# Dividing the weighted sum of v rows between TensorE and VectorE by the stage of the work beside it

### Which function is being tuned?

```python
def block(args):                       # 128 tokens at a time
    hx, ex, gx = args
    ue = u[ex]
    act = gelu(einsum('btd,bthkd->bthk', hx, ue))
    ve = v[ex]
    return einsum('bthk,bthkd->btd', gx * act, ve)
```

### What does the change do?

A function of the slot now says which rows VectorE adds; the ranks that the semaphores count follow from it, and nothing else changes. Item 1 gives VectorE 32 of its 64 rows, items 14 and 15 give it 16 each, the last 16 slots of a group's last item give it 4, and all other slots three in eight. That makes 362 rows of 1,024 on VectorE, where there were 256.

```diff
-DS = 3
+def on_dve(s):
+    n, k = divmod(s, SLOTS)
+    if n == 1:
+        return k % 4 >= 2
+    if n >= ITEMS - 2 or k >= SLOTS - 16 and n == last(GROUP_OF[n]):
+        return k % 4 == 3
+    return k % 8 in (3, 6, 7)
+
+DVE_ROWS = [0]
+for _s in range(TOTAL):
+    DVE_ROWS.append(DVE_ROWS[-1] + on_dve(_s))
+
+def dve_rank(s):
+    return DVE_ROWS[s]
+
 def pe_rank(s):
-    return s // 4 * 3 + min(s % 4, 3)
+    return s - DVE_ROWS[s]
+
+def last_on_pe(n):
+    return max(k for k in range(SLOTS) if not on_dve(SLOTS * n + k))
...
-                    if old % 4 == DS:
-                        pool.wait_ge(s_vdve, old // 4 + 1)
+                    if on_dve(old):
+                        pool.wait_ge(s_vdve, dve_rank(old) + 1)
...
-                s = 4 * q + DS
                 xo = XB[:, n % 4, :]
                 dve.wait_ge(s_wgt, q + 1)
-                dve.wait_ge(s_land[s % RING], 16 * (s // RING + 1))
-                if q:
-                    dve.wait_ge(s_vdve, q)
-                stt(out=xo, in0=ring[:, s % RING, D:2 * D], scalar=wgt[:, k + DS:k + DS + 1], in1=xo,
-                    op0=ALU.mult, op1=ALU.add).then_inc(s_vdve, 1)
+                for s in range(4 * q, 4 * q + 4):
+                    if not on_dve(s):
+                        continue
+                    dve.wait_ge(s_land[s % RING], 16 * (s // RING + 1))
+                    if dve_rank(s):
+                        dve.wait_ge(s_vdve, dve_rank(s))
+                    c = s % SLOTS
+                    stt(out=xo, in0=ring[:, s % RING, D:2 * D], scalar=wgt[:, c:c + 1], in1=xo,
+                        op0=ALU.mult, op1=ALU.add).then_inc(s_vdve, 1)
...
                         for j in range(3):
-                            r = 3 * q + j
+                            if on_dve(4 * q + j):
+                                continue
+                            r = pe_rank(4 * q + j)
...
                     if s % 4 == 2:
-                        add_row(4 * q + 2)
+                        if not on_dve(4 * q + 2):
+                            add_row(4 * q + 2)
```

More of the change, by code:

```diff
@@ L640, in finish @@
                 dve.wait_ge(s_vused, pe_rank(SLOTS * (n + 1)))
-                dve.wait_ge(s_vdve, SLOTS // 4 * (n + 1))
+                dve.wait_ge(s_vdve, dve_rank(SLOTS * (n + 1)))
                 tt(xo, xo, acc[:, :], ALU.add).then_inc(s_xo, 1)
@@ L1162, in add_row @@
                                    ring[:, s % RING, D + j * 512:D + (j + 1) * 512], start=(k == 0),
-                                   stop=(k == SLOTS - 2))
+                                   stop=(k == last_on_pe(n)))
                 mm.then_inc(s_vused, 1)
```

### What did one profiled run look like?

How to read it: one execution, slowest core, us unless ns; L and a number is a source line. 1 busy time by engine, 2 the same in 40 slices (tenths; PEclk the granted TensorE clock), 3 DMA queues, 4 the chain that set the end, 5 groups by cost and what they waited for, 6 DMA issues and landing times.

```text
span 3768.4 us, 33881 instructions
## 1 busy us (share of the span) xinstructions
PE 3079.2 (82%) x11216; PEld 1944.1 (52%) x11216; DVE 2541.8 (67%) x5477; ACT 1058.6 (28%) x2116; POOL 1223.4 (32%) x1039
## 2 busy tenths in 40 slices
PE   8587688689896989969887898969899698985766
PEld 7454465456463755636454564637556374552222
DVE  2565554676758767687667767587666876679665
ACT  2131232222522324222331224223242223422111
POOL 0132112123433334233343334323343233433443
PEclk9798899889998999989899899989999798997888
DMA  5498767498998999989998989979898898888998
GB/s 237 197 408 331 272 252 285 161 392 340 379 373 319 371 359 337 349 323 385 359 389 334 365 346 415 377 313 366 355 356 341 321 387 327 335 340 331 421 418 345
DMA packets 181036, 1282.43 MB, mean 340 GB/s; under 512 B 21120, under 2 KB 21376, under 8 KB 27904
## 3 DMA queue, kind: packets, MB, share of 16 engines
q0 software_dynamic: 147456, 1073.81, 72.3%
q1 hardware_dynamic: 31104, 198.07, 13.3%
q10 hardware_dynamic: 2304, 8.39, 0.5%
HBM read 1271.80 MB, written 8.39 MB: 340 GB/s over the span
## 4 chain that ended last, share of the span: by engine, by line
PE 60%; DVE 16%; DMA 11%; issue 6%; ACT 6%; POOL 1%; ACTq 0%; DVEq 0%; POOLq 0%
PE acc L1161 26%; DMA ring<-in_peer,idx 10%; PE pD L937 8%; PE pA L1126 6%; PE pA L1103 6%; DVE ring L660 4%; PE pC L937 3%; PE pD L944 3%; ACT L680 2%; PE pC L944 1%; DVE ar L611 1%; PE pB L1139 1%; PE pA L1055 1%; DVE ar L526 1%; ACT ar L809 1%
## 5 line engine op out<-in xcount | busy, mean ns | idle before, releaser
L362 POOL DMA_INDIRECT ring<-in_peer,idx x1024 | 1221.0, 1192 | 2518.7 <-PE acc L1161 2144.3
L1161 PE MATMUL acc<-ring,diag 128*128 128x512 f32 x3072 | 1562.4, 658 | 420.7 <-ACT diag L897 384.2
L660 DVE CUSTOM_DVE_ANT_0 ring<-ring,H 128x1024 f32<-128x1024 f32 x1024 | 1232.0, 1222 | 321.8 <-DMA ring<-in_peer,idx 312.7
L1161 PEld LDWEIGHTS acc<-ring,diag 128*128 128x128 f32 x3072 | 629.2, 211 | 1170.1 <-issue 675.3
L888 ACT ACTIVATE gel<-dots 128x4 f32<-128x4 f32 x256 | 52.5, 205 | 1291.5 <-DVE dots L660 1290.4
L680 ACT ACT_TABLE_LOAD x296 | 379.8, 1283 | 13.2 <-POOL maskn L350 3.2
L937 PE MATMUL pD<-hTx,wst 128*128 128x256 f32 (+1 forms) x1536 | 355.4, 389 | 30.0 <-ACT kT L716 19.3
L937 PEld LDWEIGHTS pD<-hTx,wst 128*128 128x128 f32 x1536 | 294.9, 203 | 102.6 <-issue 26.5
L897 ACT ACTIVATE diag<-ident,wgt 128x128 f32<-128x128 f32 x768 | 251.2, 392 | 312.9 <-DVE wgt L628 312.6
L635 DVE SCALAR_TENSOR_TENSOR XB<-ring,wgt,XB 128x1024 f32<-128x1024 f32 x256 | 329.0, 1285 | 9.1
L1126 PE MATMUL pA<-hTx,wst 128*128 128x256 f32 (+1 forms) x1024 | 215.3, 366 | 0.0
(11 more groups left out here) (186 smaller groups left out, 2671.3 us busy)
## 6 DMA issues: line engine op xcount, KB each, us to landing
wst<-in_w_all SPq DMA_DIRECT2D x152, 1024.0 KB, 8.9
ring<-in_w_all SPq DMA_DIRECT2D x19, 1024.0 KB, 14.6
ring<-in_peer,idx POOLq DMA_INDIRECT x1024, 9.3
ar<-in_x SPq DMA_DIRECT2D x8, 512.0 KB, 3.6
XB<-in_x SPq DMA_DIRECT2D x8, 512.0 KB, 7.9
stream<-XB ACTq DMA_DIRECT2D x8, 512.0 KB, 5.8
ar<-stream SPq DMA_DIRECT2D x8, 512.0 KB, 3.6
XB<-stream SPq DMA_DIRECT2D x8, 512.0 KB, 9.1
```

The lines of the kernel that those rows point to most:

```text
L362: pool.indirect_dma_start(ring[:, s % RING, :], None, peer[:, :], bass.IndirectOffsetOnAxis(idx[:, n % 4, k:k + 1], 0)).then_inc(s_land[s ...
L660: dve.tensor_tensor_reduce(u, u, H[:, n % 3, :], 1.0, 0.0, ALU.mult, ALU.add, dots[:, k:k + 1]).then_inc(s_dot, 1)
L1161: mm = pe.matmul(acc[:, j * 512:(j + 1) * 512], diag[:, r % RD, :], ring[:, s % RING, D + j * 512:D + (j + 1) * 512], start=(k == 0), stop ...
```

### What were the times without the change?

| what | value |
|---|---|
| time, median of 3 runs | 3771.11 us (3760.96 to 3772.7) |
| profiled execution | 3770.22 us, span 3768.4 us |
| busy, share of the span | PE 3079.2 us (82%), DVE 2541.8 (67%), ACT 1058.6 (28%), POOL 1223.4 (32%) |
| mean granted clock of TensorE | 0.904 |
| DMA | 1282.43 MB, mean 340 GB/s; the gather queue 1073.81 MB, 72.3% of 16 engines' span |
| chain that ended last, by engine | PE 60%, DVE 16%, DMA 11%, issue 6%, ACT 6% |
| chain, by line | PE acc L1161 26%, DMA ring<-in_peer,idx 10%, DVE ring L660 4% |
| idle of POOL before its gathers (L362) | 2518.7 us, of which 2144.3 until PE acc L1161 |
| idle of DVE before its dot products (L660) | 321.8 us, of which 312.7 until the gather landed |

### What did the forecast say?

TensorE was taken as the fuller engine except beside routing, with the gather limiting the pairs' gain. 8 us for each of six pairs, 14 in item 1 and 3 in item 0 gave 65 us: 3706 us, range 3645 to 3772.

### Did it help?

Run time went down by 1.0%.

The changed kernel takes 3735.31 us (median of 6 runs, 3721.51 to 3740.21), against 3771.9 us before (6 runs): 36.6 us less, a ratio of 0.990 with a 95% interval of 0.988 to 0.992. The profiled execution took 3733.51 us, with a span of 3731.7 us.

What follows compares the result with a forecast made beforehand.

Steps and rivals of the forecast that it cites:

- TensorE is the fuller engine there, and VectorE has room: In a pair's projections: TensorE busy 274.31 of 300 us, VectorE 214.33, rising to near 232 and still not the fuller.
- TensorE loses at least 182 us of work: Over all 106 moved rows: at 1.72 us each, TensorE is relieved of at least 182 us.
- The term of 14 us for item 1: In item 1: 16 moved rows save 14 us, with the DMA share at 0.74 but the front having its own chain.
- The 8 us for a pair: In each of six pairs: 14 moved rows shorten the time by 8 us, 48 us in all.
- The cap: In a pair's projections: the 300 us stretch can shrink by about 11 us before the gather binds it.
- The 3 us for item 0: In item 0: 6 moved rows save 3 us.
- The way to the other side: VectorE's added rows delay dot products and front, TensorE's clock drops, half of 136 us lands: near 3830 us; slower, chance 0.16.

Runs made afterwards that it cites:

- 36 rows of the pairs: Against the kernel before, three in eight rows on VectorE only in slots 16-47 of a pair's first item, 16-31 of its second: 3755.17 us, ratio 0.9972.
- the other 70: The changed kernel with a quarter again in slots 16-47 of a pair's first item and 16-31 of its second: 3758.59 us, ratio 0.997 to before.

### Why was the prediction right in its direction and wrong in item 1?

The prediction gave 3706 us, 65 us less than before, with a range of 3645 to 3772. Measured were 3735.3 us, 36.6 us less (ratio 0.990, interval 0.988 to 0.992): the direction and the range hold, the size is a little over half. The range ran up to no gain at all, so that it held says little.

**The main cause of the measured outcome** is TensorE's relief in the six pairs, worth a third of what the moved matmuls cost. 106 rows at 1.72 us (full clock) are 182 us. With TensorE relieved and VectorE multiplying only 4 of 1,024 columns of the moved rows, so that the output lacks them, the kernel was 58.4 us faster. With VectorE's cost alone, TensorE keeping its rows, it was 10.6 us slower. Together they gave 36.6 us, of which the pairs' slots show 34.0 us in the two traces (2666.9 to 2632.9 us). With item 1 put back to a quarter on VectorE, 84 of the 90 rows still moved lie in the pairs, and that kernel was 29.7 us faster than the one before (ratio 0.9937); with item 1 alone changed, the time stayed.

**"TensorE is the fuller engine there, and VectorE has room" held.** In a pair's projections VectorE was forecast to stand near 232 of 300 us, below TensorE; measured were 230.2, and TensorE at 261.9. 136 us of VectorE's work went in; alone, 130 us of it cost 10.6 us, and 21.8 us by the difference between the changed kernel and the one without most of that cost (58.4 - 36.6; the two intervals overlap by a hair, 0.9813 to 0.9886 and 0.988 to 0.992).

**"TensorE loses at least 182 us of work" failed.** Its busy time fell by 130.5 us, from 3079.2 to 2948.7, and only 36.7 us of that left the span: its idle time rose by 93.8 us. The price of a row was right (1.72 us at full clock in the changed kernel too); what the sum left out is that the work which stays gets slower and waits more. A row's matmul took 678 ns on average instead of 658, and all other matmuls of TensorE 1612.8 us instead of 1591.4 (the union of their records). In a pair of items 14 moved rows were priced at 24 us: TensorE's busy time fell by 18.5 us (380.3 to 361.9 us, averaged over six pairs), 12.8 us of that became idle time (64.1 to 77.0), and 5.7 us left the pair. So more was lost to waiting than to slower work. VectorE's load is not the main reason: with most of its cost left out, TensorE's idle time was still 773.9 us, 84.7 more than before. The three of TensorE's waits that grew most, together by 54.9 us, first before and then after, with the total in us, the number of waits and the longest: the rows for their diagonals, the transposes of the SSD scan's output for ScalarE, and those of the attention weights for VectorE:

```profile
PE acc L1161 <- ACT diag L897: 384.2, 118, 14.5
...
PE pC L1041 <- ACT ar L793: 36.6, 8, 5.7
...
PE pB L1072 <- DVE ar L530: 23.1, 19, 4.5
```

```profile
PE acc L1186 <- ACT diag L922: 409.9, 116, 16.5
...
PE pC L1066 <- ACT ar L816: 49.0, 8, 7.4
PE pB L1097 <- DVE ar L550: 39.9, 23, 3.3
```

The mean granted clock of the profiled execution falls with the number of rows that TensorE keeps, over kernels that differ only in how the rows are divided and what VectorE does with them:

| rows on TensorE | mean granted clock | what was moved |
|---|---|---|
| 768 | 0.904 | nothing |
| 768 | 0.904 | nothing; VectorE's cost added |
| 752 | 0.901 | item 1 |
| 732 | 0.896 | 36 rows of the pairs |
| 698 | 0.891 | the other 70 |
| 678 | 0.890 | all but item 1's |
| 662 | 0.890 | all, hardly any cost on VectorE |
| 662 | 0.885 | all |

The last two have the same rows on TensorE, so their number is not all that counts. No run held the clock while rows were moved; how much of the lost relief is the clock's and how much the waits' own stays open.

**The term of 14 us for item 1 was the step that failed: alone it measured 0.** With item 1 alone changed, the kernel took 3770.4 us beside 3770.0 before (ratio 1.0002, 0.9984 to 1.002). With item 1 alone put back in the changed kernel it took 3743.3 us (ratio 0.9937, 0.9911 to 0.9962), which is 8 us more than the changed kernel by the medians and 14 us by the ratios and would fit the forecast; yet item 1 itself was not longer in that trace (350.7 us beside 352.2), and the difference of the two traces lies in the pairs (2653.1 us beside 2632.9), whose rows are divided alike. Why that kernel takes longer is open. The forecast had taken TensorE's relief in item 1 to pay because TensorE was the fuller engine there and the DMA queues had room. The slots show how the 16 rows were lost. Slots 0 to 15 got 3 us shorter (90.8 to 87.6 us). Slots 32 to 47, beside which the attention of the front runs, got longer. First the kernel before, then the changed one, by windows over these slots; the columns are the window, its length, the busy time of TensorE, of its weight loads, VectorE, ScalarE and GpSimd with the number of instructions, the granted clock, the DMA share and GB/s:

```profile
578.10:661.70 83.60, 71.48 (x272) 46.77 (x272) 36.93 (x57) 24.15 (x46) 16.97 (x16) 0.91 0.75 277
```

```profile
572.00:657.50 85.50, 71.86 (x256) 48.34 (x256) 42.08 (x60) 22.93 (x42) 15.29 (x16) 0.80 0.72 273
```

TensorE runs 16 matmuls fewer (256 for 272) and is busy longer (71.86 for 71.48 us). The lower clock is why. Windows of 7 us inside these slots, of the kernel before (the two with the lowest clock between 580 and 650 us), then of the changed one:

```profile
581.00:588.00 7.00, 7.00 (x18) 3.61 (x17) 3.80 (x6) 1.74 (x5) 0.94 (x1) 0.66 0.38 158
...
609.00:616.00 7.00, 4.10 (x16) 2.58 (x16) 6.32 (x8) 3.34 (x7) 0.81 (x1) 0.79 0.82 300
```

```profile
575.00:582.00 7.00, 7.00 (x20) 3.98 (x21) 4.84 (x7) 1.63 (x5) 1.51 (x2) 0.75 0.56 224
582.00:589.00 7.00, 4.64 (x18) 2.44 (x16) 4.33 (x8) 4.20 (x8) 2.54 (x3) 0.74 0.94 334
589.00:596.00 7.00, 7.00 (x18) 4.20 (x18) 6.58 (x7) 2.38 (x5) 0.00 (x0) 0.53 0.63 262
...
603.00:610.00 7.00, 6.03 (x18) 3.78 (x18) 6.55 (x9) 3.63 (x7) 0.00 (x0) 0.50 0.85 346
610.00:617.00 7.00, 6.70 (x12) 3.12 (x12) 3.68 (x7) 0.60 (x1) 0.94 (x1) 0.57 0.10 14
```

The changed kernel drops to the lower of the clock's two levels (1.2 and 2.4 GHz; a mean of 0.50 is the lower one throughout): after stretches with gaps (4.64 of 7 us busy) it works on at half speed, at 0.50 to 0.57, where the kernel before went down only briefly. TensorE's other matmuls in item 1, the same instructions in both, took 191.0 us before and 200.5 us after (the union of their records). The rows' own matmuls took 25.1 us less (98.4 to 73.3); in all, TensorE was busy 12.5 us less in item 1 (282.8 to 270.3) and idle 12.5 us more, in the same 352.2 us. So the slower clock gave back a part, and waiting the rest. Every kernel with half of item 1 on VectorE shows a clock of 0.80 in these slots and 85.1 to 85.9 us (four traces); every kernel with a quarter shows 0.91 to 0.93 and 81.4 to 83.6 us (four traces). VectorE's load is not it: with TensorE's rows kept and VectorE loaded, the slots took 83.2 us at 0.92; relieved, and VectorE hardly loaded, 85.1 us at 0.80. The Trainium skill, "TensorE: Matmul & The Clock Gate", Part 1 (The HAM clock gate), says that the gate sets the clock by how busy the array has been recently; these traces agree, with 0.91 and 0.80 for the same stage.

**The 8 us for a pair were mis-sized: 5.7 us by the two traces.** By the trace with item 1 put back, whose pairs have the same rows, it is 2.3 us (2653.1 us for six pairs), so a single trace gives the size only roughly. The cap that was argued for it, that the gather binds once a pair's projections are 11 us shorter, was not reached: with VectorE's cost mostly out of the way the pairs got 8.6 us shorter each (2666.9 to 2615.2 us). Nor did the gather hold up VectorE's dot products more than before: 312.7 us of waiting before, 282.3 in the changed kernel, 314.1 with most of VectorE's cost left out. No run widened the gather, so the cap itself is neither shown nor refuted. Of the relief, much turned into waiting where TensorE had gaps already: TensorE's idle time in a pair, by sixteens of slots and averaged over six pairs, rose from 13.2 to 16.8 us in slots 48 to 63, from 3.4 to 6.0 in slots 64 to 79 and from 25.9 to 29.0 in the last sixteen, and hardly in slots 16 to 31 (0.9 to 1.1).

**The 3 us for item 0** are 2.2 us in the traces, too little to tell from the spread between executions.

**The way to the other side** that the prediction named, near 3830 us, was that VectorE's added rows delay the dot products and the front, that TensorE waits at a lower clock, and that half of VectorE's 136 us lands on the chain without a gain. It had a part of the truth: TensorE waited more and was granted a lower clock. Its price was wrong: VectorE's cost was 10.6 us alone.

### What carries over to other kernels?

When work moves off the fuller of two engines, price the relief by what the stage can shed, not by what the moved work cost: here 182 us of matmuls gave 58 us, and VectorE's 136 us cost 11 to 22. Where the relieved engine is TensorE and the stage beside it is a chain of short waits, new gaps may lower its clock and slow the work that stays, so such a stage (item 1, 0 us for 16 rows) should be timed alone. An average over a long stretch (in item 1 TensorE was busy 264.71 of 295 us) hides such a stage; cut it finer before putting a price on it.

### What did the runs show that was not expected?

The clock's pattern in item 1 comes back from kernel to kernel: the changed kernel and the one with item 1 alone changed both show 0.80 in the same sixteen slots, with lengths of 85.5 and 85.9 us. With TensorE keeping its rows, VectorE took 106 more multiply-adds of 1.2 us beside its dot products for 10.6 us in all, a twelfth of their busy time of 129.9 us, although it was 67% busy before.

Executions of one kernel also differ with the clock. Of 29 of the kernel before, the two with the lowest mean granted clock (0.901) took 3781.8 and 3783.0 us, the six with 0.909 and 0.910 took 3756.5 to 3762.4 us. Which of the two comes from the other these runs do not show.
